# Delta-net value stage of a decoder layer: two value units in each of the first four inverse steps, chunks of four heads in the last four, four rounds

### Which function is being tuned?

```python
u = lax.linalg.triangular_solve(a_mat, v_beta, left_side=True, lower=True, unit_diagonal=True)
w = lax.linalg.triangular_solve(a_mat, k_beta * jnp.exp(g)[..., None], ...)
def step(S, inp):                       # a scan over the chunks of a head
    v_new = u_c - jnp.einsum('bhcd,bhde->bhce', w_c, S)
    o = jnp.einsum(..., q_c * jnp.exp(g_c)[..., None], S) + jnp.einsum('bhij,bhje->bhie', qk_c, v_new)
    S = S * jnp.exp(g_last)[..., None, None] + jnp.einsum('bhcd,bhce->bhde', ..., v_new)
    return S, o
...
o_gdn = (rms_norm(o_gdn, gdn_norm_w) * jax.nn.silu(z)).reshape(B, T, GDN_WIDTH)
o = jnp.concatenate([o_gdn, o_sb, o_mem], axis=-1)
return o @ w_out
```

### What does the change do?

Steps 0 to 3 take two value units each, the gate rows (two eighths a step) and one head of `w_out` a step; the query rows go to steps 3 to 5. Steps 5 to 7 carry the chunks of heads 0 to 3 in eleven hops (four, four and three a step). The rounds are four, with heads 4 to 7 in each, and one or two heads of `w_out`. Heads 4, 5 and 6 of `w_out` and the norm and gate of heads 4 to 7 come behind the rounds. The keys and key ends of heads 0 to 3 are loaded chunk by chunk (256 KB each) by ACT's queue into one slot; each of the two tiles has one buffer. The slot ring of the stage has three places in place of five, and both product groups of an inverse step use one bank.

```diff
+VALUE_UNITS = [(U_V, 0), (U_V, 1), (U_Q, 0), (U_V, 2), (U_Z, 0), (U_Z, 1), (U_V, 3), (U_W, MIXED[0])]
...
-VALUE_RING = RAW - 1
-OWN_SLOT = RAW - 1
+VALUE_RING = RAW - 3
+OWN_SLOT, V_SLOT, EARLY_SLOT = RAW - 1, RAW - 2, RAW - 3
...
-FILLS = [cuts(filling(h), PLACES + (h == 0)) for h in range(GH)]
...
+FILLS = [[value(1, 12, 30), value(1, 30, SPLIT_MM)], *([value(2 * h + 1, 0, 24), value(2 * h + 1, 24, SPLIT_MM)] for h in range(1, 4))]
+for _h in range(3):
+    FILLS[_h] += [rows(U_Z, 2 * _h) + rows(U_Z, 2 * _h + 1) + value(2 * _h + 2, 0, 16), value(2 * _h + 2, 16, SPLIT_MM) + mixed(_h)]
+FILLS[3] += [rows(U_Z, 6) + rows(U_Z, 7), mixed(3) + rows(U_Q, 1)]
+FILLS += [[rows(U_Q, 2), rows(U_Q, 3), rows(U_Q, 4), rows(U_Q, 5)], [rows(U_Q, 6), rows(U_Q, 7), mixed(4), []]]
+FILLS += [[mixed(h - 1)[:1], [], mixed(h - 1)[1:], []] for h in (6, 7)]
+FIRST_FILL = value(1, 0, 12)
...
+HOPS = [("new", 0), ("state", 0)] + [(kind, n) for n in range(1, TB) for kind in ("rest", "new", "state")][:-1] + [("out", LAST)]
+ROUNDS = [[(h, n) for h in range(HALF, GH)] for n in range(TB)]
...
+ROUND_FILLS = [[[], [(MIXED[GH - 1], U_W, 0)], [(MIXED[GH - 1], U_W, 1)]]]
+ROUND_FILLS += [[[], [(head, U_W, 0)], [(head, U_W, 1)]] for head in range(HALF - 1)]
...
+            def hop(i):
+                kind, n = HOPS[i]
+                if kind == "rest":
+                    pe.wait_ge(s_e_state, HALF * n)
+                    pe.wait_ge(s_early_keys_in, 16 * n)
+                    for h in range(HALF):
+                        mm = pe.matmul(EARLY_PS[:, h, :], early_key[:, h, :], early_state[:, h, :], start=True, stop=True)
+                    mm.then_inc(s_e_rest_mm, 1)
...
+                elif kind == "state":
+                    pe.wait_ge(s_e_new, n + 1)
+                    pe.wait_ge(s_early_ends_in, 16 * (n + 1))
...
             def step(h):
...
+                if h >= EARLY_STEP:
+                    hop(4 * (h - EARLY_STEP))
                 pe.wait_ge(s_prod, 2 * h + 1)
...
+                if h >= EARLY_STEP:
+                    hop(4 * (h - EARLY_STEP) + 1)
                 pe.wait_ge(s_x, 3 * h + 3)
...
+                if h >= EARLY_STEP:
+                    hop(4 * (h - EARLY_STEP) + 2)
...
+                if EARLY_STEP <= h < GH - 1:
+                    hop(4 * (h - EARLY_STEP) + 3)
...
             for i in range(len(ROUNDS)):
                 advance(i)
...
-            for d in range(DB - 1):
-                fold(d)
-            turn_outputs(GH - 1)
-            fold(DB - 1)
+            fill([(HALF - 1, U_W, pair) for pair in range(PAIRS)])
+            turn_outputs(range(HALF, GH - 1))
+            turn_outputs([GH - 1])
+            fill([(head, U_W, pair) for pair in range(PAIRS) for head in range(HALF, GH - 1)])
+            for d in range(DB):
+                fold(d)
...
+            early_new_values(0)
+            take_queries()
+            act.wait_ge(s_e_state_mm, 1)
+            load_chunk(act, early_end, "key_ends", 1, s_early_ends_in)
+            load_lows(act, HALF + 2)
+            act.wait_ge(s_e_rest_mm, 1)
+            load_chunk(act, early_key, "keys", 2, s_early_keys_in)
+            early_new_values(1)
...
+            measure(range(HALF, GH))
+            norm(range(HALF, GH))
+            for h in range(HALF, GH):
+                apply_gate(h)
             add_partial(0)
             add_partial(1)
-            norm(FINISHED[-1])
-            apply_gate(GH - 1)
```

More of the change, by code:

```diff
@@ L80 @@
 LAST_MIXED = GH - 1
-VALUE_UNITS = [(U_V, 0), (U_V, 1), (U_V, 2), (U_Q, 0), (U_Q, 1), (U_V, 3), (U_Q, 2), (U_Q, 3), (U_V, 4), (U_Q, 4),
-               (U_Q, 5), (U_V, 5), (U_Q, 6), (U_Q, 7), (U_V, 6), (U_Z, 0), (U_Z, 1), (U_Z, 2), (U_Z, 3), (U_V, 7)]
-VALUE_UNITS += [(U_Z, _n) for _n in range(4, GH)] + [(U_W, _head) for _head in MIXED]
+VALUE_UNITS = [(U_V, 0), (U_V, 1), (U_Q, 0), (U_V, 2), (U_Z, 0), (U_Z, 1), (U_V, 3), (U_W, MIXED[0])]
+for _h in range(1, GH // 2 - 1):
+    VALUE_UNITS += [(U_V, 2 * _h + 2), (U_Z, 2 * _h), (U_Z, 2 * _h + 1), (U_V, 2 * _h + 3), (U_W, MIXED[_h])]
+VALUE_UNITS += [(U_Z, GH - 2), (U_Z, GH - 1), (U_W, MIXED[GH // 2 - 1])] + [(U_Q, _n) for _n in range(1, GH)]
+VALUE_UNITS += [(U_W, _head) for _head in MIXED[GH // 2:]]
 UNITS_VALUES = len(VALUE_UNITS)
@@ L87 @@
 GATES_BANK = 6
-MIX_BANK = (3, 6)
-OUT_BANK = (0, 1, 3, 6)
+MIX_BANK = (4, 5)
+OUT_BANK = (0, 1, 2, 3)
 QUERY_ROW_BANKS, GATE_ROW_BANK = (1, 3), 6
-TURN_BANK = (4, 5, 7, 2)
+TURN_BANK = (4, 5, 6, 7)
 QUERY_BANKS = ((0, 1), (2, 3))
@@ L126, in place_units @@
     slot += [(c + 1) % RAW for c in range(UNITS_MEM, VAL0)]
[L127 to L132, removed]
+    big = {VALUE_AT[U_V, h]: (V_SLOT if h % 2 else EARLY_SLOT) for h in range(GH)}
+    big.update({VALUE_AT[U_W, head]: LO_SLOT + i for i, head in enumerate(range(4, GH))})
+    big.update({VALUE_AT[U_Q, n]: LO_SLOT + i for i, n in enumerate(range(4, GH))})
+    big.update({VALUE_AT[U_W, 3]: V_SLOT})
+    big.update({Q0 + i: HI_SLOT + i for i in range(4)})
+    big.update({Q0 + 4: PART_SLOT + 1 - V6_HALF, Q0 + 8: V_SLOT, Q0 + 9: EARLY_SLOT, Q0 + 10: LO_SLOT, Q0 + 11: LO_SLOT + 1})
+    big.update({Q0 + 12: PART_SLOT + V6_HALF, Q0 + 13: PART_SLOT + 2 + V6_HALF, Q0 + 14: LO_SLOT + 2, Q0 + 15: LO_SLOT + 3})
     ring = 0
@@ L137, in place_units @@
         else:
-            slot.append(order[ring % VALUE_RING])
+            slot.append(ring % VALUE_RING)
             ring += 1
@@ L159 @@
 QUERY_BEGUN = 1
[L162 to L174, removed]
@@ L177, in cuts @@
[L177 to L186, removed]
-FILLS = [cuts(filling(h), PLACES + (h == 0)) for h in range(GH)]
-CHUNKS_OF = {h: 4 * (h // 4) for h in range(GH - 2)}
@@ L193, with rows, mixed, value @@
[L193 to L196, removed]
+QUERIES_TURNED, GATES_TURNED, EARLY_STEP = 5, 4, 5
+def rows(u, n):
+    return [(2 * n, u, 0), (2 * n + 1, u, 0)]
+def mixed(n):
+    return [(MIXED[n], U_W, pair) for pair in range(PAIRS)]
+def value(h, first, stop):
+    return [(h, U_V, m) for m in range(first, stop)]
@@ L201 @@
 ACTIVE = 4
[L202 to L208, removed]
+EARLY_BANK, QK_BANK = 0, 3
+HEAD_BANK = {4: 2, 5: 1, 6: 6, 7: 7}
+ROUND_FILLS = [[[], [(MIXED[GH - 1], U_W, 0)], [(MIXED[GH - 1], U_W, 1)]]]
+ROUND_FILLS += [[[], [(head, U_W, 0)], [(head, U_W, 1)]] for head in range(HALF - 1)]
 KEYS_BEGUN, VALUES_BEGUN = 12, 12
@@ L1875, in _ @@
             sp.dma_start(core.ln1_columns[:, :, :].rearrange("p i k -> p (i k)"), dram["ln1_columns"]).then_inc(core.s_ln1, 16)
[L1876 to L1883, removed]
+            load(*range(VAL0 + RAW + 1, unit(GH - 1, Q) + 1))
+            load_keys()
+            load(*(unit(head, U_W) for head in MIXED[4:7]))
+            load(*range(Q0, Q0 + 5), unit(3, U_W), unit(MIXED[7], U_W))
+            load(*(unit(head, U_W) for head in (4, 5, 6, 7, 0, 1, 2)))
             load(*range(Q0 + 5, Q_EARLY))
@@ L1964, in fill, with query_keys @@
                         project(h, (m, m + 1))
-            def query_keys(some):
-                pe.wait_ge(s_y[Q], 1)
-                pe.wait_ge(s_copied, GH)
-                for h in some:
[L1971 to L1979, removed]
+            def query_keys():
+                pe.wait_ge(s_keys_in, 32)
+                pe.wait_ge(s_qk_t, HALF)
+                for h in range(HALF, GH):
+                    pe.matmul(qk_ps(h), chunk(key_of(h), LAST), query(h), start=True, stop=True).then_inc(s_qk, 1)
@@ new lines, in hop @@
+            def hop(i):
[6 more added lines that the diff above has]
+                    mm.then_inc(s_e_rest_mm, 1)
+                    if n == LAST:
+                        pe.wait_ge(s_y[Q], 1)
+                        for h in range(HALF):
+                            pe.matmul(qk_ps(h), early_key[:, h, :], query(h), start=True, stop=True).then_inc(s_qk, 1)
+                elif kind == "new":
+                    if n:
+                        pe.wait_ge(s_e_rest, HALF * n)
+                    else:
+                        pe.wait_ge(s_copied, GH)
+                        pe.wait_ge(s_xt, 2 * HALF)
+                        pe.wait_ge(s_v_beta, HALF)
+                    for h in range(HALF):
+                        mm = pe.matmul(EARLY_PS[:, h, :], chunk(inv_t_of(h), n), chunk(values_of(h), n), start=True, stop=True)
+                    mm.then_inc(s_e_new_mm, 1)
+                elif kind == "state":
+                    pe.wait_ge(s_e_new, n + 1)
+                    pe.wait_ge(s_early_ends_in, 16 * (n + 1))
+                    for h in range(HALF):
+                        mm = pe.matmul(EARLY_PS[:, h, :], early_end[:, h, :], early_new[:, h, :], start=True, stop=True)
+                    mm.then_inc(s_e_state_mm, 1)
+                else:
+                    pe.wait_ge(s_e_new, TB)
+                    pe.wait_ge(s_q_run, 1)
+                    pe.wait_ge(s_qk_t, HALF)
+                    for h in range(HALF):
+                        pe.matmul(o_ps(h), core.exp_run[:, h, :], early_state[:, h, :], start=True, stop=False)
```

(192 more changed lines are left out.)

73 lines of the change are left out of this document (36 added, 37 removed).

### Where does the old version spend its time?

One profiled execution on the slowest core, in us unless ns is written; L12 is line 12 of the kernel. 1 busy time (PEld: TensorE's weight loads), 2 busy tenths in 40 slices (PEclk: granted clock), 3 DMA queues, 4 the chain that ended last, 5 costly groups with the idle time before them and its releaser, 6 DMA issues. The chain is left out here.

```text
span 1009.3 us, 9934 instructions; the slowest of 8 cores (998.5 to 1009.3 us)
## 1 busy us (share of the span) xinstructions
PE 763.0 (76%) x3550; PEld 496.6 (49%) x3550; DVE 612.2 (61%) x1200; ACT 246.3 (24%) x550; POOL 227.0 (22%) x197
## 2 busy tenths in 40 slices
PE   2899999998999799999989899753534354444445
PEld 2686777677888466667565699410111011010111
DVE  6974566563378434455353386668585858585656
ACT  4585445542233112211211310201010101010000
POOL 2000121210033100000000047463443343434100
PEclk9899999999999999999999998875775675757667
DMA  9917576746421355565999959999999999999994
GB/s 292 316 60 236 118 194 183 213 147 200 137 84 55 88 168 180 192 222 163 338 342 335 340 179 342 310 342 343 340 333 331 336 342 335 343 335 342 334 342 163
DMA packets 54193, 252.19 MB, mean 250 GB/s; under 512 B 14560, under 2 KB 18944, under 8 KB 25600
## 3 DMA queue, kind: packets, MB, share of 16 engines
q0 software_dynamic: 18432, 134.23, 39.1%
q1 hardware_dynamic: 31536, 113.92, 34.8%
q10 hardware_dynamic: 4176, 3.41, 1.8%
HBM read 243.66 MB, written 7.88 MB: 249 GB/s over the span
## 5 line engine op out<-in xcount | busy, mean ns | idle before, releaser
L2493 PE MATMUL bank<-w_raw,mixes 128*64 128x512 f32 x144 | 90.0, 776 | 108.5 <-ACT mixes L2551 80.0
L426 PE MATMUL bank<-act_hi,w_hi 128*128 128x512 f32 x352 | 143.5, 408 | 0.9 <-PEq L257 0.9
L426 PE MATMUL bank<-act_lo,w_hi 128*128 128x512 f32 x352 | 139.9, 397 | 0.0
L426 PE MATMUL bank<-act_hi,w_lo 128*128 128x512 f32 x352 | 139.4, 396 | 0.0
L2493 PEld LDWEIGHTS bank<-w_raw,mixes 128*64 128x64 f32 x144 | 22.9, 173 | 175.2 <-ACT mixes L2551 91.6
L2648 DVE SCALAR_TENSOR_TENSOR act_hi_raw<-act_hi_raw,h 128x2048 f32<-128x2048 f32 x28 | 64.2, 2292 | 46.1 <-DMA act_hi_raw<-in_peer_u,expert 45.9
L426 PEld LDWEIGHTS bank<-act_hi,w_hi 128*128 128x128 f32 x352 | 66.5, 189 | 17.3 <-issue 4.5
L2493 PE MATMUL bank<-w_hi_raw,mixes 128*64 128x512 f32 x56 | 37.4, 814 | 48.4 <-ACT mixes L2551 38.2
L426 PEld LDWEIGHTS bank<-act_hi,w_lo 128*128 128x128 f32 x352 | 66.6, 189 | 14.6 <-issue 0.2
L426 PEld LDWEIGHTS bank<-act_lo,w_hi 128*128 128x128 f32 x352 | 66.6, 189 | 14.1 <-issue 1.3
L2712 POOL DMA_INDIRECT w_raw<-in_peer_v,expert x36 | 51.9, 1443 | 78.2 <-DVE acc L2664 32.9
(11 more groups left out here) (382 smaller groups left out, 1450.7 us busy)
## 6 DMA issues: line engine op xcount, KB each, us to landing
w_raw<-in_w_out SPq DMA_DIRECT2D x13, 1024.0 KB, 16.9
w_raw<-in_w_mem_kv SPq DMA_DIRECT2D x8, 1024.0 KB, 11.7
w_raw<-in_w_keys SPq DMA_DIRECT2D x8, 1024.0 KB, 11.6
w_raw<-in_w_queries SPq DMA_DIRECT2D x8, 1024.0 KB, 13.6
w_raw<-in_w_att SPq DMA_DIRECT2D x8, 1024.0 KB, 12.9
w_raw<-in_w_values SPq DMA_DIRECT2D x8, 1024.0 KB, 7.6
w_raw<-in_w_delta_queries SPq DMA_DIRECT2D x8, 1024.0 KB, 7.3
w_raw<-in_w_delta_gates SPq DMA_DIRECT2D x8, 1024.0 KB, 10.2
```

Of the source, the lines that this page charges most:

```text
L426: mm = pe.matmul(out, w, x, start=(m == 0), stop=(m == SPLIT_MM - 1))
L2493: mm = pe.matmul(bank[0:OWN, 4 + d, :], mixes[:, e % RING, :], cols(V_PLACES[e % V_SLOTS][0], d), start=False, stop=(e == STEPS - 1))
```

### How long did it take before?

| what | value |
|---|---|
| median of 3 runs (lowest, highest) | 1014.94 us (1009.5, 1024.84) |
| the profiled execution's own time | 1011.31 us |
| its span, slowest core; range over the cores | 1009.3 us; 998.5 to 1009.3 us |
| granted TensorE clock, cores | 0.872 to 0.881 |
| PE, DVE, ACT, POOL busy, share of the span | 76%, 61%, 24%, 22% |
| DMA | 252.19 MB, mean 250 GB/s |
| the eight steps and the rounds in the trace | about 334 to 503 us, and 503 to 556 us |

### What happened to the run time?

The edit cost 2.5% of the run time.

The changed kernel took 1039.4 us (median of 4 runs, 1035.33 to 1044.34) beside 1016.61 us for the kernel before in the same comparison: a ratio of 1.025, 95% interval 1.016 to 1.034. It is slower by 23 us by the medians and 25 us by the ratio, above the range of 1005 to 1034 us that was given. That it is slower is clear; whether by more than 2% the interval leaves open. The profiled execution took 1044.34 us; its slowest core, core 2, has a span of 1042.6 us.

The account below looks back on a forecast made before the run. TensorE was taken to bound the stage, with full DMA engines behind it. From about 1012 us, -5.9 (idle won) + 11.4 (steps 6 and 7) + 3 (norm) = +8.5 us gave 1020 us, range 1005 to 1034.

Parts of the forecast that it names:

- The stage's end shifts the kernel's end one for one: After the changed stage: expert gathers fill the DMA engines to the end, so a shift passes on about one for one.
- four full rounds win nearly all of 5.9 us of it: Stretches from 480 to 560 us: four full rounds in place of eleven win nearly all TensorE idle time, at most 5.9 us.
- the 2.2 us wait for the norm of heads 0 to 3: Part of the 5.9 us idle to win: one TensorE wait of 2.23 us in the kernel before.
- A low matrix lands 9.9 us after issue: Inverse steps 6 and 7: the load after the step before's third group lands 9.9 us later, so steps last at least 15.9 us.
- steps 6 and 7 idle 5.7 us each: Thin inverse steps: 10.2 us of work in at least 15.9 us while loads are saturated, 11.4 us of idle together.
- step 5 hides its own: Inverse step 5: still has two eighths of the query rows, which hide its low matrix load.
- The strongest way to over 2% slower: 256 KB key chunk loads, single-buffered in the same queue, not hidden: some 6 us for each of three, about 1038 us.
- the chance of 0.10 for slower: Whole kernel: chance 0.10 for slower, beside 0.87 for within 2% and 0.03 for faster.
- The norm of four heads behind the rounds costs 3 us: Behind the rounds: measure, norm and transposes of four heads, covered by one head of w_out, estimated at 3 us.
- The base of the forecast: Time of the kernel before, taken as about 1012 us, between its lowest run and the median.
- the sum: Whole change: -5.9 + 11.4 + 3 = +8.5 us on about 1012 us, giving 1020 us.

### Why was the prediction wrong?

The cause of the slowdown is that TensorE waits for small loads in the last inverse steps: 20.0 us for the low matrices and 6.2 us for one key chunk on the slowest core, at the same products and the same busy time (763.0 and 763.3 us in the whole kernel). Over the cores the stage's idle time rose from 9.5 to 33.9 us and its length from 226.1 to 250.3 us. With TensorE's order left as changed, and only the loads moved (the low matrices of steps 5 to 7 in one load ahead of the key chunks, the large weights held until the last chunk had landed, `w_out` ahead of the expert-query weights), the kernel took 0.9991 of the time before (0.9963 to 1.0018), in place of 1.025 (1.016 to 1.034).

Point by point:

- The stage's end shifts the kernel's end one for one: this held. The stage grew by 24.2 us (means of the cores), and the time from its end to the kernel's end only from 448.8 to 450.5 us.
- All that the change can win is TensorE's idle time, and four full rounds win nearly all of 5.9 us of it: this isn't borne out. With the loads moved, TensorE's idle time in the stage was 9.2 us, beside 9.5 us before (means of the cores): the 2.2 us wait for the norm of heads 0 to 3 shrank to 0.3 us, and waits for VectorE of 2.3 and 1.8 us came in the thin steps. The stage was 5.5 us shorter all the same (220.6 us), because as many products were busy for 211.4 us in place of 216.6; why stays open. The timed runs show 1 us less, with an interval of -4 to +2 us, and the two traces weren't taken together.
- A low matrix lands 9.9 us after issue, so steps 6 and 7 idle 5.7 us each, 11.4 us; step 5 hides its own: this is the step that failed. The mechanism, a single buffer refilled behind saturated DMA engines, was right; its size was taken from a row in which nothing else stood in that queue. The change put loads of 512 pieces of 512 B into the same queue ahead of it. The landings became 13.8 and 21.4 us, and the waits 6.0 us in step 5, which was to have none, and 14.0 us in step 6: 20.0 us in place of 11.4. Step 7 waited for none: the DMA engines had run dry by then, and its low matrix landed in 2.8 us. With four of the six chunk loads left out, those of steps 6 and 7 landed in 9.5 and 10.0 us, the figure of the prediction, and the waits were 2.1 and 6.2 us.
- The strongest way to over 2% slower is that the key chunks aren't hidden, 6 us for each of three: named, inside the chance of 0.10 for slower, and partly what came: one wait of 6.2 us. It was also underrated: with the lows out of the way two waits for key ends and one for keys came to 18.0 us.
- The norm of four heads behind the rounds costs 3 us: it cost 0.3 us; one head of `w_out`, about 2.7 us of products, covers it.
- The base of the forecast was 1012 us, and the kernel before took 1016.6 us in the comparison: 4.6 of the 19 us between 1020 and 1039.4 us are that. The rest is the change's cost, 8.5 us forecast and 23 to 25 us measured.
- Not in the sum at all: while TensorE starves, its granted clock falls and the products that follow take longer. On core 2 the granted clock was 0.67 between 520 and 540 us, and the first group of step 6 took 2.07 us in place of 1.16 us. From 490 to 549 us the groups at the low level took some 9 us more than the same groups elsewhere in that trace (an estimate from eleven of them, 0.4 to 1.4 us each). The kernel with the loads moved has the same products in the same order and gives the account for core 2: its stage took 220.5 us and the changed kernel's 255.3, 34.8 us more. Of these 26.7 us are idle time, against 26.2 us of waits for small loads, and 8.1 us are longer busy time.

Why a chunk load costs so much: a load of key ends was issued at 503.13 us and took 18.1 us under the large loads, and the low matrix of equal size behind it landed 3.9 us later. While that chunk was under way, from 503.2 to 521.2 us, ACT's queue (q10) moved few bytes for its share of the packets:

```profile
DMA packets 1319, 5.88 MB, mean 327 GB/s; under 512 B 96, under 2 KB 608, under 8 KB 642
...
q1 hardware_dynamic: 757, 5.55, 92.1%
q10 hardware_dynamic: 562, 0.33, 6.7%
```

The small queue got 562 packets through in 18 us, on 16 engines together: 1.95 a us for each, or 0.51 us a packet, most of it spent on the large queue's packets in between, which took 92.1% of the engines' time against 6.7%. At that rate 512 pieces, 32 an engine, take about 16 us, and a low matrix's 128 rows, 8 an engine, about 4 (estimates; the rate comes from the same stretch, so they describe the landings and don't test them). It isn't all of a landing: 128 rows with nothing ahead of them in the queue still took 9.5 to 10.1 us under the large loads, and what the rest is stays open.

The Trainium skill's page "DMA: Bandwidth & Descriptors", section "Queues, rings and completion order", says that an engine goes round between the queues that have work for it and drains a whole packet of one, typically 9 to 17 descriptors, before it switches. By that rule a queue of small pieces beside one of large ones is served by count and not by bytes; the trace agrees in direction, with 562 of 1319 packets as the profile counts them but only 0.33 of 5.88 MB. So does the run in which the same 256 KB lay in 128 rows of 2 KB: 13.5 us in place of 21.4 for the low matrix behind, waits of 13.0 in place of 26.2 us.

### What carries over to other kernels?

When a change thins the work between a buffer's release and its refill, price the refill with what will stand in its own queue after the change, not with the landing that the trace shows today, and count the pieces ahead as well as the bytes. Small loads that a chain waits for go ahead of everything in their queue, early, and in long rows; the large prefetches are issued in the order of first use, and late enough not to stand beside them. Holding prefetches back without sorting them only renames the wait: with the large loads held and the rest left as changed, the ratio was 1.025 again, with 20.6 us of wait for `w_out`.

### What did the runs show of the hardware?

- A 256 KB load in 128 rows of 2 KB landed in 3.6 us (median) on DMA engines that were mostly free, in 9.5 to 10.1 us beside 1 MB loads, and in 21.4 us beside them and behind one load of 512 short pieces.
- The cutting mattered under load: with nothing ahead in its queue, 256 KB in 512 pieces of 512 B took 18.1 us and 256 KB in 128 rows of 2 KB took 10.1 us. Over all six chunk loads, some of them behind others, the medians were 16.0 us (key ends) and 20.5 us (keys) for the pieces and 11.6 us for the rows.
- After a wait of 14 us TensorE's groups of eight products took 2.07 us, and 1.16 us once it had been busy again, which is the low and the high one of its two clock levels, 1.2 and 2.4 GHz. The Trainium skill's page "TensorE: Matmul & The Clock Gate", section "What's actually happening", states that the clock gate sets the lower level for an idle engine; the trace agrees with its 0.67 of granted clock in the starved stretch.
